# Sixteen throwaway TensorE products between the second and the third input slab of a hybrid decoder step

## The edit

The sixteen throwaway products become a helper. It is called once at the start, as before, and a second time within the first keys: behind the products of the second slab and ahead of the wait for the third slab's `h_hi`.

```diff
             def first_keys():
 
                 for k in range(KT):
+                    if k == KS:
+                        throwaway(OPENING)
                     for step, (a, b) in enumerate(((w_hi, h_hi), (w_lo, h_hi), (w_hi, h_lo))):
                         if step == 0:
                             pe.wait_ge(s_hi, k + 1)
...
+            def throwaway(count):
+
+                for _ in range(count):
+                    nc.tensor.matmul(t_ps[1][:, 0, :], keep["ones"][:, :], keep["ones"][:, :], start=True, stop=True)
+
             pe.wait_ge(s_set, 2)
-            for _ in range(OPENING):
-                nc.tensor.matmul(t_ps[1][:, 0, :], keep["ones"][:, :], keep["ones"][:, :], start=True, stop=True)
+            throwaway(OPENING)
```

## The program it belongs to

```python
def project(h, w_in, pos):
    n, s, _ = h.shape
    z = h @ w_in
    za = z[..., :IN_A].reshape(n, s, 3, A_HEADS, 2, HEAD_DIM)
    zb = z[..., IN_A:IN_A + IN_B].reshape(n, s, 3, N_GROUPS, B_HEADS, HEAD_DIM)
    zg = z[..., IN_A + IN_B:]
    ...

qa, ka, va, qb, kb, vb, ga, gb = project(rmsnorm(xp, mix_pre_norm[l]), w_in[l], pos_p)
oa = diff_finish(diff_attn_prompt(qa, ka, va, lam), subln_w[l], lam_init, xp.dtype)
...
xp = merge_branches(xp, oa, combine_groups(outs, lses), ga, gb, w_b_up[l], w_out[l], mix_post_norm[l])
xp = swiglu_ffn(xp, ffn_pre_norm[l], w_gu[l], w_down[l], ffn_post_norm[l])
```

## Where the time went without the edit

| | before |
|---|---|
| time, median of 3 runs | 603.33 us (603.24 to 604.79) |
| profiled execution (not timed beside its profile): span of the slowest core, core 4 | 601.4 us |
| spans of cores 0 to 7 | 600.9, 599.9, 600.3, 599.1, 601.4, 600.4, 600.7, 599.8 us |
| mean granted TensorE clock, die 0 and die 1 | 0.995, 0.992 |
| busy: TensorE, VectorE, ScalarE, GpSimd | 97%, 45%, 33%, 16% |
| chain that ended last, by engine | TensorE 90%, VectorE 4%, DMA 2%, ScalarE 2% |
| DMA share of the 16 engines, core 4, 5 to 40 us | 0.87 to 1.02 |
| TensorE waits for `h_hi`, core 4 | 4.5 us in 2 waits, the longest 2.5 us |

### One profiled run, no edit

The page is one execution under the profiler, slowest core; times in us unless marked ns, Lnnn a source line. Parts: engine busy times, 40 slices in busy tenths (PEclk is TensorE's granted clock), DMA queues, the critical chain, the costliest instruction groups (busy, mean ns, idle before and its releaser), DMA issues.

```text
span 601.4 us, 11804 instructions; the slowest of 8 cores (599.1 to 601.4 us)
## 1 busy us (share of the span) xinstructions
PE 584.9 (97%) x4816; PEld 531.2 (88%) x4816; DVE 271.0 (45%) x678; ACT 198.9 (33%) x445; POOL 95.9 (16%) x122
## 2 busy tenths in 40 slices
PE   6999999999999999999999999999999999999995
PEld 6999998888789888889788888888999999999995
DVE  2683886522365325642465425654553632221002
ACT  3873245234225223323243324324353310001110
POOL 4830201121123322232222211000000000000000
PEclk9898999999999999999999999999999999999999
DMA  8997437633257868789363625239987698888980
GB/s 233 308 299 251 142 28 230 188 116 120 87 174 214 171 213 236 219 223 267 141 200 105 212 101 176 87 108 308 275 286 242 204 292 286 279 286 290 292 271 37
DMA packets 34869, 123.24 MB, mean 205 GB/s; under 512 B 5776, under 2 KB 9520, under 8 KB 31824
## 3 DMA queue, kind: packets, MB, share of 16 engines
q1 hardware_dynamic: 25056, 83.33, 44.2%
q0 software_dynamic: 9760, 39.16, 22.1%
HBM read 119.97 MB, written 7.96 MB: 213 GB/s over the span
## 4 chain that ended last, share of the span: by engine, by line
PE 90%; DVE 4%; DMA 2%; ACT 2%; issue 2%; SPq 0%; DVEq 0%
PE p_z L953 18%; PE p_z L933 18%; PE m_b L1806 13%; PE m_b L1822 7%; PE p_z L1052 5%; PE p_z L923 4%; PE p_t L1003 4%; PE p_scores L988 3%; PE p_scores L860 2%; PE p_z L1039 2%; PE m_b L1786 2%; PE p_z L1020 2%; DMA p_prob<-xT 2%; PE p_scores L980 2%; PE p_t L994 1%
## 5 line engine op out<-in xcount | busy, mean ns | idle before, releaser
L953 PE MATMUL p_z<-p_whi,h_hi 128*128 128x256 f32 x336 | 98.1, 292 | 0.5 <-ACT p_val L1227 0.5
L953 PE MATMUL p_z<-p_wlo,h_hi 128*128 128x256 f32 x336 | 94.2, 280 | 0.0
L953 PE MATMUL p_z<-p_whi,h_lo 128*128 128x256 f32 x336 | 94.2, 280 | 0.0
L1806 PE MATMUL m_b<-m_h,ring 128*128 128x136 f32 x672 | 78.2, 279 | 0.0
L1806 PEld LDWEIGHTS m_b<-m_h,ring 128*128 128x128 f32 x672 | 78.0, 190 | 0.0
L933 PE MATMUL p_z<-h_hi,p_whi 128*128 128x344 f32 (+1 forms) x224 | 73.5, 328 | 0.0
L953 PEld LDWEIGHTS p_z<-p_whi,h_hi 128*128 128x128 f32 x336 | 63.2, 188 | 9.0 <-issue 4.5
L933 PE MATMUL p_z<-h_lo,p_whi 128*128 128x344 f32 (+1 forms) x224 | 71.1, 318 | 0.0
L933 PE MATMUL p_z<-h_hi,p_wlo 128*128 128x344 f32 (+1 forms) x224 | 71.0, 317 | 0.0
L953 PEld LDWEIGHTS p_z<-p_wlo,h_hi 128*128 128x128 f32 x336 | 63.3, 188 | 0.0
L953 PEld LDWEIGHTS p_z<-p_whi,h_lo 128*128 128x128 f32 x336 | 63.3, 188 | 0.0
(11 more groups left out here) (299 smaller groups left out, 910.9 us busy)
## 6 DMA issues: line engine op xcount, KB each, us to landing
ring<-w_own SPq DMA_DIRECT2D x90, 512.0 KB, 5.0
p_raw<-w_sections SPq DMA_DIRECT2D x13, 1024.0 KB, 8.3
old_win_sample<-state_win POOLq DMA_DIRECT2D x8, 512.0 KB, 9.1
p_kT<-w_sections SPq DMA_DIRECT2D x3, 1024.0 KB, 12.5
p_pages<-xT SPq DMA_DIRECT2D x4, 516.0 KB, 14.6
p_prob<-w_sections SPq DMA_DIRECT2D x2, 1024.0 KB, 7.1
p_pages<-w_sections SPq DMA_DIRECT2D x2, 1024.0 KB, 7.2
p_raw<-w_own SPq DMA_DIRECT2D x4, 512.0 KB, 5.2
```

What stands on the lines that cost most here:

```text
L953: mm = nc.tensor.matmul(z[:, 0:CW], a[:, k, tok], b[:, k, :], start=(k == 0 and part_ == 0), stop=(k == KT - 1 and part_ == 2))
L1806: mm = nc.tensor.matmul(out, w[:, k * P:(k + 1) * P], h2[:, k, :], start=(k == 0), stop=(k == KT - 1))
```

## Expected

TensorE was taken to bound the kernel. A core without a gap pays the batch's 3.6 us, 2.9 us over the slowest core before, weighed down to 2.3 us added: 605.6 us, range 603.5 to 607.2.

## Measured

The edit hardly moved the run time (+0.43%).

The kernel with the change takes 606.12 us (median of 12 runs, 605.53 to 606.80), the kernel before 603.38 us (12 runs): 2.7 us more, a ratio of 1.0043 with a 95% interval of 1.0033 to 1.0053. The profiled execution took 605.64 us; its span was 603.7 us.

A forecast was written before the change was run, and what follows sets the result against it.

The forecast's parts named there:

- That TensorE bounds the kernel and the delay reaches the end: TensorE is busy for 97% of the span, so what delays it in the first 20 us reaches the end almost whole.
- The sixteen products cost 3.6 us: New batch ahead of the third slab: 32 records at 0.1125 us each on TensorE at the full clock, 3.6 us.
- A core with a gap (idle time ahead of the third slab) of 2.5 us pays 1.1 us: On core 4, 2.46 us of idle time between second and third slab hides part of the batch, leaving 1.1 us.
- The batch keeps the clock up in the third slab: On core 4 the third slab took 3.53 us at half clock; holding the clock up would give back 1.4 us.
- The cores without a gap decide the metric: Ahead of the third slab, gapless cores pay all 3.6 us; core 6 reaches 604.3 us, 2.9 over the slowest before.
- The strongest way out: Most cores have core 4's gap and half clock, the batch holds their clock: 603.0 us; within 0.3% given chance 0.36.

## Afterwards

### Why the prediction was right

The main cause: the sixteen throwaway products hold TensorE, which bounds the kernel, for 3.49 us, and on the cores that end last there is hardly any idle time for them to fall into. On the slowest core of the profile after, the third slab's `h_hi` was ready 0.1 us after the second slab was done, and TensorE came to it 3.2 us later. The time went from 603.38 to 606.12 us, by 2.7 us. That it is the products and not some other effect of the edit is shown by two kernels that differ in them alone and have further throwaway products between those of the mean of squares, which keep the clock up there: 609.25 us with them, 606.50 us without.

- **That TensorE bounds the kernel and the delay reaches the end: right.** Thirty-two products instead of sixteen took 610.10 us, 6.9 us over the kernel before; they held TensorE for 7.06 us, and that arrived almost whole.
- **The sixteen products cost 3.6 us: right, 0.1 us too high.** They measured 3.49 us on every core, at the full clock.
- **A core with a gap (idle time ahead of the third slab) of 2.5 us pays 1.1 us: right in kind.** Cores paid by how early their second slab ended: 0.6 to 1.8 us on the five whose first slab ran at the full clock, 2.4 to 3.5 us on the three whose first slab ran largely at the half clock. With eight products, 1.7 us on TensorE, the whole cost was 0.4 us.
- **The batch keeps the clock up in the third slab: borne out.** In the kernel before, two of eight cores ran the third slab at the half clock, for 3.3 and 3.5 us instead of 2.1 to 2.3. In the five profiles with a batch ahead of it, of eight, sixteen or thirty-two products, none of 40 cores did. In the profiles without one, four of 22 cores did for at least a part of it: the two before, none of eight with the sixteen products ahead of the fifth slab, and two of the six with throwaway products behind the mean alone. Over the third and fourth slab together this gives back 1.3 and 1.5 us on the two cores of the kernel before, where 1.4 was forecast, and nothing on the others. The Trainium skill, on its page "TensorE: Matmul & The Clock Gate", section "Part 1: The HAM clock gate", says that the moment at which the clock changes varies from run to run with the same kernel. The runs agree: over the twelve of the kernel with the change the mean granted clock of core 0 lay between 0.992 and 0.998. It differs by core as well: in one execution the first slab took from 2.27 to 3.78 us.
- **The cores without a gap decide the metric: right, and the term that mattered.** The prediction took 2.9 us from such a core and weighed it down to 2.3 us, because the late cores vary between executions; 2.7 us were measured, with an interval of 2.0 to 3.2 us. The weighing down was not needed, though the two sizes can't be told apart. Which cores they are was not foreseeable: the forecast named cores 5 and 6, and in the profile after these had gaps of 2.2 and 1.5 us, while cores 1 and 4 had next to none. So the forecast's sum for one core (3.6 us on a core of 600.7 us) is not what the profile shows: there the slowest core ended its first keys 1.5 us later than the slowest core before, and short waits behind them made up the other 0.8 us of 2.3. That the size came out so near is in part luck. Moreover, a core does not lack a gap by chance alone: on all four that lacked one (5 and 6 before, 1 and 4 after) the first slab ran at the half clock, so that the core comes late to the second as well, and then pays for most or all of the batch. The penalties add up on the same core, and the metric takes the worst of eight: between the two kernels with filler products behind the mean of squares the average of all core spans rose by 1.8 us and the time by 2.75 us.
- **The strongest way out, that most cores have the gap and get their clock back: did not happen.** In the profile after one core of eight had a gap of 2.5 us or more (2.8 us), and none had one as long as the batch.
- **Not foreseen: a half-clock stretch behind the mean of squares, about 1.5 us for a core that has it, which comes and goes by core.** It was on three cores before and on six after, so it could have been the cost. With filler products that take it away in both kernels, the batch still cost 2.75 us (609.25 against 606.50 us), so it isn't the main one; a share of it in the 2.7 us isn't ruled out.

Open: eight products cost 0.4 us and sixteen 2.7 us. The 2.3 us between them are more than the 1.7 us by which the batch grew, and the cost of thirty-two over sixteen, 4.2 us, is more than 3.5. These excesses of about 0.6 us are as large as the spread of single runs, and may hold a share of the stretch behind the mean (on six cores with sixteen, on one in each of two profiles with eight, on three with thirty-two). The mean granted clock over all cores of all runs points that way for eight products, 0.9952 against 0.9944 of the kernel before on the same chip, which is 0.5 us of full clock in 600; with thirty-two it was 0.9944 on that chip, and with sixteen 0.9940 on another. That doesn't settle it. Whether sixteen products before the fifth slab cost more than before the third wasn't settled by the times either.

### What to carry to other kernels

Filler that keeps TensorE's clock up is free only as far as it is shorter than the idle time on the slowest core, not on the core whose gap one happens to look at: list the gap on every core, and size the filler by the smallest. Here two of eight cores had none, and no size of filler that was tried made the kernel faster. Where filler is run ahead of a wait, a wait that is already met doesn't cut it short. And the price of a batch can be read before it is tried: records of the same product at the full clock, less the gap ahead of the next real product.

### What the runs showed of the hardware

- Idle gaps of like length had unlike effects: a gap of 2.5 us was followed by the half clock on core 4 of the kernel before, and one of 2.5 us on core 0 was not. The timeline of core 0 of that kernel, whose third slab took 18.93 - 16.63 = 2.30 us:

```profile
16.63 0.98 PE L860 MATMUL p_scores<-h_hi,p_whi 128*128 128x388 f32 x4 [2.54 <-ACT h_hi L1165]
...
18.93 0.88 PE L860 MATMUL p_scores<-h_hi,p_whi 128*128 128x388 f32 x4
```
- The granted clock fell to 0.50 with TensorE never idle, shortly behind 1.84 us of products with two columns each, and stayed there for 3.4 us. With two throwaway products behind each of the eight, none of 14 cores had this. The row and the windows of the kernel before, of core 4:

```profile
46.42 1.84 PE L894 MATMUL p_t<-ones,p_val 128*128 128x2 f32 x16
...
44.00:49.50 5.50, 5.50 (x55) 5.47 (x54) 2.42 (x5) 2.93 (x6) 0.00 (x0) 1.00 0.89 302
49.50:52.90 3.40, 3.40 (x17) 3.40 (x17) 2.55 (x5) 1.87 (x3) 0.00 (x0) 0.50 0.98 327
```

- Over the 96 core spans of the 12 runs after, the mean granted clock sorts the cores: 0.998 goes with 599.6 us, 0.995 with 601.4 us, 0.992 with 603.5 us on average. In the profile after, each step is one more half-clock stretch ahead of the kernel's end on seven of the eight cores; core 7, at 0.993, had one, and a longer one at its end, where TensorE has no more work. In all twelve runs the slowest core was at 0.990 to 0.993.
